# Wider up products, and a new order around attention, in a transformer layer on eight cores

**Trace summary.** How to read it: one execution, slowest core, us unless ns; L and a number is a source line. 1 busy time by engine, 2 the same in 40 slices (tenths; PEclk the granted TensorE clock), 3 DMA queues, 4 the chain that set the end, 5 groups by cost and what they waited for, 6 DMA issues and landing times.

```text
span 595.3 us, 8717 instructions; the slowest of 8 cores (592.9 to 595.3 us)
## 1 busy us (share of the span) xinstructions
PE 583.6 (98%) x3508; PEld 518.7 (87%) x3508; DVE 369.8 (62%) x539; ACT 309.2 (52%) x507; POOL 35.7 (6%) x83
## 2 busy tenths in 40 slices
PE   8989999999999999999999999999999999999996
PEld 6868898888888888899988999988999998998994
DVE  3756953845756588687766856647664645545524
ACT  5676741453556436776564854535645445345322
POOL 0004010000000000010002100000001000000001
PEclk9999999999999999999999999999999999999999
DMA  8997425322332232224875483532584464564401
GB/s 210 315 315 226 137 75 137 103 76 77 111 110 76 88 134 70 72 72 142 240 252 164 157 271 120 177 141 72 206 257 173 174 222 171 162 232 172 142 0 72
DMA packets 28536, 91.16 MB, mean 153 GB/s; under 512 B 7984, under 2 KB 9008, under 8 KB 21712
## 3 DMA queue, kind: packets, MB, share of 16 engines
q1 hardware_dynamic: 28496, 90.60, 47.1%
HBM read 89.54 MB, written 1.05 MB: 152 GB/s over the span
## 4 chain that ended last, share of the span: by engine, by line
PE 92%; DMA 4%; SPq 2%; DVE 1%; ACT 1%; issue 0%; POOL 0%; DVEq 0%; POOLq 0%; ACTq 0%
PE banks L156 27%; PE banks L158 27%; PE banks L157 27%; DMA x_row<-in_x 4%; PE banks L1542 4%; PE banks L1522 2%; PE banks L1532 2%; PE banks L1523 2%; PE banks L1499 1%; SPq L468 1%; SPq L456 0%; PE banks L1679 0%; ACT x_row L653 0%; PE banks L1764 0%; SPq L465 0%
## 5 line engine op out<-in xcount | busy, mean ns | idle before, releaser
L1288 DVE TENSOR_TENSOR ring_lo<-raws,ring_hi 128x2048 fp32r<-128x2048 f32 x52 | 117.7, 2288 | 34.9 <-ACT ring_hi L767 34.9
L156 PE MATMUL banks<-w_lo,x_hi 128*128 128x512 f32 x256 | 102.0, 398 | 2.3 <-DVE w_lo L1009 2.3
L767 ACT ACTIVATE ring_hi<-raws 128x2048 fp32r<-128x2048 f32 x52 | 98.0, 1915 | 7.2 <-DMA raws<-in_stream 5.1
L158 PE MATMUL banks<-w_hi,x_lo 128*128 128x512 f32 x256 | 100.0, 390 | 0.0
L157 PE MATMUL banks<-w_hi,x_hi 128*128 128x512 f32 x256 | 99.7, 390 | 0.0
L156 PE MATMUL banks<-hT_lo,ring_hi 128*128 128x256 f32 x304 | 86.0, 283 | 0.0
L158 PE MATMUL banks<-hT_hi,ring_lo 128*128 128x256 f32 x304 | 86.0, 283 | 0.0
L157 PE MATMUL banks<-hT_hi,ring_hi 128*128 128x256 f32 x304 | 86.0, 283 | 0.0
L156 PEld LDWEIGHTS banks<-w_lo,x_hi 128*128 128x128 f32 x256 | 48.1, 188 | 12.5 <-issue 2.3
L157 PEld LDWEIGHTS banks<-hT_hi,ring_hi 128*128 128x128 f32 x304 | 58.3, 192 | 0.6
L156 PEld LDWEIGHTS banks<-hT_lo,ring_hi 128*128 128x128 f32 x304 | 58.3, 192 | 0.5
(11 more groups left out here) (219 smaller groups left out, 1147.5 us busy)
## 6 DMA issues: line engine op xcount, KB each, us to landing
raws<-in_stream SPq DMA_DIRECT2D x52, 1024.0 KB, 6.8
x_row<-in_x SPq DMA_DIRECT2D x16, 512.0 KB, 5.4
x_raw<-in_xT SPq DMA_DIRECT2D x14, 512.0 KB, 4.9
keys_raw<-in_w_in SPq DMA_DIRECT2D x12, 512.0 KB, 9.2
keys_raw<-in_w_in SPq DMA_DIRECT2D x8, 256.0 KB, 7.7
own_raw<-in_own_xT SPq DMA_DIRECT2D x4, 288.0 KB, 12.9
x_raw<-in_xT SPq DMA_DIRECT2D x4, 256.0 KB, 5.5
own_rows<-in_own_x SPq DMA_DIRECT2D x1, 1024.0 KB, 8.4
```

The source lines that it names most:

```text
L156: pe.matmul(out, w_hi, x_lo, start=start, stop=False)
L158: return pe.matmul(out, w_lo, x_hi, start=False, stop=stop)
L767: act.activation(ring_hi[ring_slot(j)], raws[raw_slot(j)], ACT.Copy).then_inc(ring_hi_done, 1)
L1288: dve.tensor_tensor(ring_lo[ring_slot(j)], raws[raw_slot(j)], f32(ring_hi[ring_slot(j)]), ALU.subtract).then_inc(ring_lo_done, 1)
```

**Timings so far.**

| what | value |
|---|---|
| median of three runs | 596.27 us |
| profiled execution, its own time | 597.22 us |
| its span (slowest core) | 595.3 us |
| TensorE (PE) busy | 583.6 us, 98% |
| VectorE (DVE) busy | 369.8 us, 62% |
| ScalarE (ACT) busy | 309.2 us, 52% |
| TensorE share of the chain that ended last | 92% |
| TensorE busy from 120 to 220 us | 100.00 of 100 us |
| granted TensorE clock, all cores | 0.997 to 0.999 |

**Task.**

```python
for l in range(DEPTH):
    h = _rmsnorm(x, norm_mix_pre[l])
    proj = h @ w_in[l]                       # q, k, v, pool input
    ...                                      # rope, causal attention a0 - lam * a1, subln, pooling
    mixed = jnp.concatenate([o_attn, o_pool], axis=-1) @ w_out[l]
    x = x + _rmsnorm(mixed, norm_mix_post[l])
    h = _rmsnorm(x, norm_cross_pre[l])
    m = _rmsnorm(mem, norm_mem[l])
    ...                                      # cq, ckv, softmax over 256 memory tokens, co
    x = x + _rmsnorm(co @ w_co[l], norm_cross_post[l])
    h = _rmsnorm(x, norm_mlp_pre[l])
    z = jnp.square(jax.nn.relu(h @ w_up[l])) @ w_down[l]
    x = x + _rmsnorm(z, norm_mlp_post[l])
```

**Change tried.** The high and low parts of h are laid out side by side in one tile, hT. An up unit multiplies each high weight block with both parts at once (512 columns), eight in a run, then each low weight block with the high part (256 columns), eight in a run, so that high x high + low x high stands in one half of a bank and high x low in the other. ScalarE copies one half out, VectorE adds the other, and one more VectorE instruction does relu and square. The up unit now uses two banks of PSUM instead of one. x_own lies elsewhere and is loaded later. In the gaps of the main loop the transposes come directly behind the value products and ahead of the scores. In the long attention one copy comes ahead of exponentials. The last transposes before the MLP come in groups of 1, 1, 2, 2 and 2 blocks instead of four groups of 2. The diff is whole.

```diff
--- before.py
+++ after.py
@@ -290,21 +290,22 @@
         probs = place("probs", VALUES, 2048, 2, D)
         cqT_hi = place("cqT_hi", VALUES, 4096, KD, TOK, dtype=F32R)
         cqT_lo = place("cqT_lo", VALUES, 6144, KD, TOK, dtype=F32R)
-        hT_hi = place("hT_hi", SIDE, 7680, KD, TOK, dtype=F32R)
-        hT_lo = place("hT_lo", SIDE, 11776, KD, TOK, dtype=F32R)
+        hT = place("hT", SIDE, 9728, KD, 2, TOK, dtype=F32R)
+        hT_hi, hT_lo = hT[:, :, 0], hT[:, :, 1]
         coT_hi, coT_lo = hT_hi, hT_lo
         pT_hi = place("pT_hi", SIDE, 0, KD, TOK, dtype=F32R)
         pT_lo = place("pT_lo", SIDE, 2048, KD, TOK, dtype=F32R)
         gain_cross_post = place("gain_cross_post", SIDE, 6144, D)
         gain_mlp_post = place("gain_mlp_post", KEYS, 2048, D)
-        x_own = place("x_own", SIDE, 9728, 2, D)
+        x_own = place("x_own", SIDE, 7680, 2, D)
         z_mix = place("z_mix", SIDE, 0, 2, D)
         z_own = place("z_own", KEYS, 0, 2, D)
         act_hi = [place(f"act_hi{s}", VALUES, 4096 + 1024 * s, 2, TOK, dtype=F32R) for s in range(4)]
         act_lo = [place(f"act_lo{s}", VALUES, 4096 + 1024 * s + 512, 2, TOK, dtype=F32R) for s in range(4)]
-        relu = [place(f"relu{s}", VALUES, BANK * s, BANK) for s in range(2)]
+        up_part = [place(f"up_part{s}", VALUES, BANK * s, 2, TOK) for s in range(2)]
+        up_sum = [place(f"up_sum{s}", VALUES, 2560 + BANK * s, 2, TOK) for s in range(2)]
         up_rows = place("up_rows", VALUES, 2048, BANK)
-        squared = [place(f"squared{s}", VALUES, 1024 + BANK * s, BANK) for s in range(2)]
+        squared = [place(f"squared{s}", VALUES, 1024 + BANK * s, 2, TOK) for s in range(2)]
 
         mask_then_gain = sb("mask_then_gain", [P, D])
         mask = gain_mix_post = mask_then_gain[:]
@@ -383,7 +384,8 @@
         pT_mm, pT_hi_done, pT_lo_done = sem("pT_mm"), sem("pT_hi_done"), sem("pT_lo_done")
         coT_mm, coT_hi_done, coT_lo_done = sem("coT_mm"), sem("coT_hi_done"), sem("coT_lo_done")
         up_rows_mm, up_rows_copied = sem("up_rows_mm"), sem("up_rows_copied")
-        relu_done, sq_done, act_hi_done, act_lo_done = (sem("relu_done"), sem("sq_done"), sem("act_hi_done"),
+        up_copied, summed = sem("up_copied"), sem("summed")
+        sq_done, act_hi_done, act_lo_done = ( sem("sq_done"), sem("act_hi_done"),
                                                         sem("act_lo_done"))
         power_done = sem("power_done")
         stored = sem("stored")
@@ -406,18 +408,24 @@
 
 
         WIDE_BANK = {"mix": (0, 4), "co": (6, 0), "down": (2, 4)}
-        TALL_BANK = {"ck": (2, 2, 2, 0), "cv": (6, 7, 4, 5), "cq": (4, 5, 6, 7), "up": (0, 1, 6, 7)}
-        XT_BANK = (((2, 3), (0, 1)), ((2, 3), (4, 5, 6, 7)))
+        TALL_BANK = {"ck": (2, 2, 2, 0), "cv": (6, 7, 4, 5), "cq": (4, 5, 6, 7)}
+        UP_BANKS = (0, 6)
+        XT_BANK = (((2, 3), (0, 1)), ((2, 3), (4, 5, 6, 7, 3)))
+        XT_SIZES = (((4, 4), (4, 4)), ((4, 4), (1, 1, 2, 2, 2)))
         OT_BANK = (2, 3)
         UP_ROWS_BANK = 2
         PT_BANK = ((6, 7), (0, 1))
         COT_BANK = (2, 3, 4, 5)
 
+        def up_banks(n):
+
+            return ps[:, UP_BANKS[n % 2]:UP_BANKS[n % 2] + 2]
+
         def tall_bank(kind, n):
             return ps[:, TALL_BANK[kind][n % 4]]
 
 
-        XT = [(norm, r, bank, range(n * KD // len(banks), (n + 1) * KD // len(banks)))
+        XT = [(norm, r, bank, range(sum(XT_SIZES[norm][r][:n]), sum(XT_SIZES[norm][r][:n + 1])))
               for norm in range(2) for r, banks in enumerate(XT_BANK[norm]) for n, bank in enumerate(banks)]
 
         def xt_groups(norm, tile):
@@ -552,15 +560,16 @@
 
                 for j in range(5):
                     unit_load(j)
-                sp.wait_ge(scores_mm, TOTAL_CHUNKS)
-                sp.dma_start(x_own, a["own_x"].rearrange("(t p) n -> p t n", p=P)).then_inc(x_own_in, 16)
                 sp.wait_ge(shift_done, len(ROWS))
                 sp.dma_start(gain_mix_post, a["norm_mix_post"].partition_broadcast(P)).then_inc(post_gain_in, 16)
                 for j in range(5, 8):
                     unit_load(j)
                 sp.wait_ge(value_mm, len(VALUE_STEPS))
                 sp.dma_start(gain_cross_post, a["norm_cross_post"].partition_broadcast(P)).then_inc(cross_gain_in, 16)
-                for j in range(8, AT["up", 0]):
+                unit_load(8)
+                sp.wait_ge(oT_mm, 2)
+                sp.dma_start(x_own, a["own_x"].rearrange("(t p) n -> p t n", p=P)).then_inc(x_own_in, 16)
+                for j in range(9, AT["up", 0]):
                     unit_load(j)
                 sp.wait_ge(step_mm, AT["cv", 2] + 1)
                 sp.dma_start(gain_mlp_post, a["norm_mlp_post"].partition_broadcast(P)).then_inc(mlp_gain_in, 16)
@@ -878,11 +887,10 @@
                     value_copy((h - 1, 1, 0))
                     o_copy(h - 2)
                     value_copy((h - 1, 1, 1))
+                    value_copy((h - 1, 1, 2))
                     exps((h, 1, 0), (0,))
-                    value_copy((h - 1, 1, 2))
-                    exps((h, 1, 0), (1,))
                     value_copy((h - 1, 1, 3))
-                    exps((h, 1, 0), (2, 3))
+                    exps((h, 1, 0), (1, 2, 3))
                     split(h)
                     exps((h, 1, 1))
                     tall_high("ck", h - 1, ckT_hi[:, 2 * h - 2:2 * h], ck_hi_done)
@@ -984,9 +992,13 @@
                     kind, n = STEPS[s]
                     if kind == "up":
                         act.wait_ge(step_mm, s + 1)
-                        if n >= 2:
-                            act.wait_ge(sq_done, n - 1)
-                        act.activation(relu[n % 2], tall_bank("up", n), ACT.Relu).then_inc(relu_done, 1)
+                        if n >= 3:
+                            act.wait_ge(summed, n - 2)
+                        if n == 0:
+                            act.activation(up_sum[0], up_banks(0)[:, 0].rearrange("p (d s) -> p d s", d=2), ACT.Copy
+                                           ).then_inc(up_copied, 1)
+                        else:
+                            act.activation(up_part[n % 2], up_banks(n)[:, :, :TOK], ACT.Copy).then_inc(up_copied, 1)
                         act.wait_ge(sq_done, n + 1)
                         if n >= 4:
                             act.wait_ge(step_mm, AT["down", n - 4] + 1)
@@ -1424,13 +1436,18 @@
                 for s in range(AT["up", 0], len(STEPS)):
                     kind, n = STEPS[s]
                     if kind == "up":
-                        dve.wait_ge(relu_done, n + 1)
+                        dve.wait_ge(up_copied, n + 1)
                         if n >= 2:
                             dve.wait_ge(act_lo_done, n - 1)
-                        dve.tensor_tensor(squared[n % 2], relu[n % 2], tall_bank("up", n), ALU.mult).then_inc(sq_done, 1)
+                        if n:
+                            dve.tensor_tensor(up_sum[n % 2], up_banks(n)[:, :, TOK:], up_part[n % 2], ALU.add
+                                              ).then_inc(summed, 1)
+                            dve.wait_ge(summed, n)
+                        dve.scalar_tensor_tensor(squared[n % 2], up_sum[n % 2], 0.0, up_sum[n % 2], ALU.max, ALU.mult
+                                                 ).then_inc(sq_done, 1)
                         dve.wait_ge(act_hi_done, n + 1)
-                        dve.tensor_tensor(act_lo[n % 4], squared[n % 2].rearrange("p (d s) -> p d s", d=2),
-                                          f32(act_hi[n % 4]), ALU.subtract).then_inc(act_lo_done, 1)
+                        dve.tensor_tensor(act_lo[n % 4], squared[n % 2], f32(act_hi[n % 4]), ALU.subtract
+                                          ).then_inc(act_lo_done, 1)
                     if s == AT["up", 0]:
                         low(AT["up", 2])
                     if s + RING < len(STEPS):
@@ -1547,10 +1564,10 @@
                     row, moved, used = gap_after(t, what)
                     if used:
                         values(used)
+                    if moved:
+                        transpose(moved)
                     if row:
                         scores(row)
-                    if moved:
-                        transpose(moved)
 
 
                 pe.wait_ge(const_done, 1)
@@ -1629,15 +1646,13 @@
                     pe.wait_ge(ring_lo_done, s + 1)
                     return (w.rearrange("p (k n) -> p k n", k=blocks) for w in (ring_hi[ring_slot(s)], ring_lo[ring_slot(s)]))
 
-                def tall(kind, n, x_hi, x_lo, amid={}):
+                def tall(kind, n, x_hi, x_lo):
 
 
                     hi, lo = unit(AT[kind, n], KD)
                     for i in range(2):
                         cols = slice(i * P, (i + 1) * P)
                         for k in range(KD):
-                            if (i, k) in amid:
-                                amid[i, k]()
```

(27 more changed lines are left out.)

**After the run.** The kernel now needs 0.59% less time.

The kernel after takes 593.20 us, the median of six runs (592.58 to 593.45), against 596.82 us for the kernel before over six runs beside them. The ratio is 0.9941, interval [0.9928, 0.9955]: 3.6 us by the medians, 3.5 by the ratio.

The account below looks back on a forecast made before the run. The prediction took TensorE, busy 98% of the span, to bound the kernel. Its terms summed as 596.3 - 3.1 - 0.5 - 0.1 = 592.6 us; it predicted 592.5 us, range 590.7 to 594.2.

Parts of the forecast that it names:

- The main mechanism: MLP up units on TensorE: 32 of 48 products become 16 wider ones, 5.75 to 5.55 us a unit, about 3.1 us saved.
- The added work: Up units: one VectorE addition of 0.69 us each, ScalarE's copy replacing its relu at 0.60 us; no TensorE wait expected.
- The feared 603 us: Rival, MLP: longer chain ends too late, each of 15 units waits 0.69 us, adding 10.4 us; slower by over 0.2%: chance 0.02.
- The groups of 1, 1, 2, 2 and 2: Last transposes before the MLP: first high and low part ready sooner, 0.5 us back of TensorE's 0.70 us wait.
- The transposes beside the value products: Gaps of the main loop: TensorE stays as busy, with no idle time in that stretch; 0.1 us saved.
- The late load of the residual rows: Residual rows loaded later: over 10 us until they are needed, no time counted for it.

**Why the prediction was right, and where it was not.**

The forecast was 592.5 us and faster; the measured time is 593.2 us, 3.6 us below the kernel before, where the terms of the forecast add up to 3.7. The main mechanism was right, but one term had the wrong sign, one gain was not counted, and one condition of the main term was not seen. The changed parts of the kernel account for 3.0 us, so that the total came out so close is partly luck. Below, a stretch is the time from the start of one TensorE instruction to the start of another, median of the eight cores.

**The main cause is the smaller number of products on TensorE in the up units.** The forecast said that a product costs its columns plus some 13 ns, so that 32 products of 256 columns made into 16 of 512 save 0.2 us in each of 15 units, 3.1 us in all. Measured from start to start in the kernel before, 12 products of 512 columns took 2.72 us and 48 of 256 took 5.75; at 2.4 GHz their columns alone are 213 and 107 ns, which leaves 13 ns of each step of 227 and 120. An up unit fell from 5.75 to 5.56 us, and the stretch from the first to the last down product, with 14 up units within, from 167.3 to 164.6 us. With each wide product made as two narrow ones, and all else as in the kernel after, that stretch was 167.3 us again, and the kernel took 596.65 us, as before (ratio 0.9998 [0.9983, 1.0013]). The up unit ahead of that stretch then took 0.17 us more too, so the wide products give 2.9 us in all, where 3.1 was forecast. The records of one product, 390 and 283 ns, would have promised 2.8 us for each unit (32 x 283 - 16 x 390 ns), or 42 us in all: they overlap, and only the steps between starts add up.

The Trainium skill, TensorE: Matmul & The Clock Gate, "Wait — 56ns, not 53.3ns?", has the same form, columns at 2.4 GHz plus a fixed part for each matmul, but with 2.5 ns; here the trace shows 13 ns for products with a weight load each, and the measurement decides. The Trainium skill, TensorE: Matmul & The Clock Gate, "Back-to-back issue gap", gives about 131 ns for a stream of weight loads and matmuls at 512 columns; this trace shows 227.

**Not seen: part of the gain needs the runs.** The forecast priced every product alone and took no account of the width of its neighbour. With wide and narrow products in turn, the same number of each, the stretch from the first to the last down product was 165.8 us and the kernel took 595.3 us: some 5 ns for each pair, 1.2 us of the 2.7. The whole time rose by 2.1 us, the median span of the cores by 1.2, so the rest is scatter of the slowest core. Even 1.2 us more than 593.2 would lie outside the forecast's range of 590.7 to 594.2 us; the price of the single product was enough only because the change did put the products in runs.

**The added work lies beside the path**, as forecast. Copy, addition, relu with square, cast and subtraction end 7.1 us or more before the products that use them, but only 1.7 us before in the first unit, 4.4 in the second and 1.8 in the last; TensorE has no wait for them. The feared 603 us, with TensorE waiting 0.69 us in each of 15 units, did not come, since in the alternating order another down unit and another up unit lie between an up unit and the down unit that uses it. The forecast filled both engines for some 7 us of the 11 us of a pair of units; VectorE has 6.7 us, ScalarE 5.1 (two casts of 1.92 us, the copy and the high part of 0.60 and 0.63).

**The groups of 1, 1, 2, 2 and 2** of the last transposes were to give 0.5 us. They gave 0.4: with four groups of two put back, the stretch from these transposes to the first down product was 9.95 us instead of 9.57, and a wait of 0.7 us for hT came back. The wait is gone, but the third block is late in its place.

**The transposes beside the value products** were to give 0.1 us, since TensorE had no idle time there. This step failed. The stretch from the first score product to the last transposes of the short attention grew from 68.5 to 69.1 us. The first transposes are now asked for as soon as the loop reaches them, and the combination of head 0 on VectorE is not done; before, the scores filled that time. With the old order in this first gap alone the stretch was 68.34 us: the new order costs 0.74 us there, and the other gaps together earn 0.15. That an engine is always busy says that nothing held it so far, not that its instructions may be put in any order: what had to be looked up was when VectorE ends the combination.

**The copy ahead of the exponentials** had no term in the forecast. It gave 0.3 us: with the old order of ScalarE put back, a wait of 0.3 us for a copied transpose returned, and the long attention took 53.39 us instead of 53.05. The wait stood in the profile before.

**The late load of the residual rows** was said to have over 10 us until it is needed. It is issued at 307.1 us and VectorE reads the rows at 320.05, which is 13 us; but the load takes 7.3 of them and lands at 314.4. The margin is 5.6 us, and nothing waits.

**In sum**, by the stretches: -2.7 and some -0.2 for the up units, -0.4 for the groups, -0.3 for the copy, +0.6 for the transposes: -3.0 us. The remaining -0.7 between the two profiled executions lies between the first projection product (at about 7 us) and the first product of the core's own tokens (at about 79 us), where the change touches nothing; over eight kernels, these two and six with one edit each, all with the same instructions there, that stretch ran from 70.4 to 71.4 us. So it is scatter of that stage, and as the time is that of the slowest core, it takes in the core that lost most there. The median span of all cores in all runs has less of it: 590.35 us in the six runs of the kernel after, 593.50 in sixteen runs of the kernel before on another occasion, 3.15 us less. The interval of the measured 3.5 us is 2.7 to 4.3 us (0.0045 and 0.0072 of 596.8); the 3.0 and 3.15 lie in it, and how much of the rest is scatter stays open.

**What to carry to other kernels.**

On a full TensorE, price a change by the step from one start to the next, never by the time of one record: wider products then save a small fixed part for each product less, and here 1.2 of the 2.7 us came only because products of one width followed each other. Before an instruction is moved forward on a full engine, look up when its input ends on the other engine; one early instruction in the first round can cost more (0.74 us) than the new order earns in all the others (0.15). Short waits that stand on every core at the same place can be taken away one at a time, and a stretch from start to start over all cores shows them to 0.1 us where the total can't.

**What the runs showed of the hardware that was not expected.**

Changing the width of TensorE's products at every instruction cost some 5 ns for each pair of 512 and 256 columns, against eight and eight in runs: 165.8 us instead of 164.6 for a stretch with 14 units of 16 pairs. Products of 256 columns alone took 167.3 us whether their three kinds came in turn or in runs. Why is not shown; whether it is the weight load or something else in TensorE was not tried.

A wait costs more than the idle time that the profile has for it. At the first transposes of the short attention, timeline of the kernel after, TensorE and then the VectorE instruction that it waits for, the combination of head 0:

```profile
153.81 0.39 PE L158 MATMUL banks<-w_hi,x_lo 128*128 128x512 f32 x1
154.71 0.66 PE L1549 MATMUL banks<-ident,keys_raw 128*128 128x128 f32 x4 [0.52 <-DVE keys_raw L1157]
...
153.37 1.28 DVE L1157 SCALAR_TENSOR_TENSOR keys_raw<-keys_raw,attention_small 128x1024 f32<-128x1024 f32 x1
```

The combination ends at 154.65 us, and the transposes start at 154.71.

The idle time of 0.52 us counts from the end of the record of 0.39 us, but the next product could have started 0.227 us after the start: the step is 0.90 us, 0.67 more than the usual one. With the scores ahead of the transposes in this gap alone, the whole stretch was 0.74 us shorter. The other way round, a wait can be real with no idle time shown: the third block of hT held TensorE for 0.15 us (a step of 0.27 instead of 0.12) inside the record of the product before, at the last transposes before the MLP.
